# Transformer layer on eight cores: x loaded a second time, transposed, in place of 32 transposes on TensorE

**Trace summary.** The page is one execution under the profiler, slowest core; times in us unless marked ns, Lnnn a source line. Parts: engine busy times, 40 slices in busy tenths (PEclk is TensorE's granted clock), DMA queues, the critical chain, the costliest instruction groups (busy, mean ns, idle before and its releaser), DMA issues.

```text
span 566.2 us, 7206 instructions; the slowest of 8 cores (558.5 to 566.2 us)
## 1 busy us (share of the span) xinstructions
PE 335.4 (59%) x2642; PEld 203.1 (36%) x2642; DVE 173.0 (31%) x296; ACT 86.5 (15%) x186; POOL 206.9 (37%) x149
## 2 busy tenths in 40 slices
PE   2799999869999998975655000000000456566477
PEld 2777868649888875831012000000000000000022
DVE  0900611140322743100000765776777100000011
ACT  2533234233323322100011000000000000000001
POOL 0884657506214640000000153975499323230000
PEclk9899999898999999996575555555555755555569
DMA  8999999989969999999999999999999999999992
GB/s 230 340 341 338 337 343 320 323 279 333 343 205 328 363 303 308 335 336 344 348 341 309 347 342 343 344 340 311 335 343 347 341 342 336 323 342 346 333 351 102
DMA packets 27348, 182.82 MB, mean 323 GB/s; under 512 B 3313, under 2 KB 3857, under 8 KB 6321
## 3 DMA queue, kind: packets, MB, share of 16 engines
q1 hardware_dynamic: 17810, 114.97, 60.3%
q0 software_dynamic: 9216, 67.11, 35.0%
q10 hardware_dynamic: 288, 0.27, 0.3%
HBM read 182.09 MB, written 0.26 MB: 322 GB/s over the span
## 4 chain that ended last, share of the span: by engine, by line
DMA 52%; PE 31%; DVE 7%; issue 4%; POOL 3%; ACT 3%; DVEq 0%; ACTq 0%; POOLq 0%; SPq 0%
DMA later<-in_u,expert_index 16%; DMA later<-in_v,expert_index 15%; DMA ring<-in_w_k 9%; DMA ring<-in_w_query 9%; PE bank L883 5%; PE bank L1003 5%; PE bank L946 3%; PE bank L942 3%; PE bank L943 3%; PE bank L1027 3%; POOL w_lo L391 2%; DMA gains<-in_gains 2%; DVE later L845 2%; PE bank L1174 1%; DMA ring<-in_w_ki 1%
## 5 line engine op out<-in xcount | busy, mean ns | idle before, releaser
L1174 PE MATMUL bank<-later,work 128*32 128x512 f32 x160 | 36.6, 1015 | 156.7 <-DVE work L850 133.2
L391 POOL TENSOR_TENSOR w_lo<-ring,w_hi 128x512 fp32r<-128x512 f32 (+1 forms) x68 | 89.5, 1336 | 81.3 <-ACT w_hi L425 80.2
L883 PE MATMUL bank<-ring,own_t 128*32 128x512 f32 x448 | 66.9, 719 | 19.2 <-DMA ring<-in_w_query 15.1
L1174 PEld LDWEIGHTS bank<-later,work 128*32 128x32 f32 x160 | 4.8, 140 | 187.9 <-issue 187.9
L368 POOL DMA_INDIRECT later<-in_u,expert_index x20 | 39.2, 1959 | 89.0 <-DVE expert_index L834 65.5
L942 PE MATMUL bank<-x_hi,w_hi 128*128 128x256 f32 x256 | 67.0, 293 | 6.8 <-ACT w_hi L425 3.7
L943 PE MATMUL bank<-x_lo,w_hi 128*128 128x256 f32 x256 | 65.4, 287 | 0.3 <-issue 0.3
L942 PEld LDWEIGHTS bank<-x_hi,w_hi 128*128 128x128 f32 x256 | 50.2, 196 | 9.8 <-issue 9.7
L425 ACT ACTIVATE w_hi<-ring 128x512 fp32r<-128x512 f32 (+1 forms) x68 | 38.7, 611 | 89.2 <-DMA ring<-in_w_k 56.5
L845 DVE SCALAR_TENSOR_TENSOR later<-later,work 128x2048 f32<-128x2048 f32 x20 | 45.9, 2296 | 19.7 <-DMA later<-in_u,expert_index 19.5
L943 PEld LDWEIGHTS bank<-x_lo,w_hi 128*128 128x128 f32 x256 | 50.1, 196 | 0.1
(11 more groups left out here) (205 smaller groups left out, 346.0 us busy)
## 6 DMA issues: line engine op xcount, KB each, us to landing
ring<-in_w_k SPq DMA_DIRECT2D x16, 1024.0 KB, 20.2
ring<-in_w_q SPq DMA_DIRECT2D x16, 1024.0 KB, 20.9
ring<-in_w_query SPq DMA_DIRECT2D x16, 1024.0 KB, 24.2
ring<-in_w_out SPq DMA_DIRECT2D x15, 1024.0 KB, 14.7
ring<-in_w_v SPq DMA_DIRECT2D x10, 1024.0 KB, 18.5
ring<-in_w_gate SPq DMA_DIRECT2D x9, 1024.0 KB, 26.4
ring<-in_w_idx SPq DMA_DIRECT2D x16, 520.0 KB, 13.8
later<-in_w_v SPq DMA_DIRECT2D x5, 1024.0 KB, 13.4
```

What stands on the lines that cost most here:

```text
L391: nc.gpsimd.tensor_tensor(WL[:, u, 0:n], w, WH[:, u, 0:n].bitcast(F32), ALU.subtract).then_inc(lo_ready, 1)
L883: ins = mm(blocks(bank, b), lhsT, w[:, BW * b:BW * (b + 1)], start=first, stop=last)
L1174: ins = mm(blocks(PEERBANK, b), DG[:, g, :], PICKED[pick_slot(n)][:, BW * b:BW * (b + 1)], start=g == 0, stop=g == PICKS - 1)
```

**Old kernel.**

- time, median of 3 runs: 567.9 us (567.12 to 569.08)
- the profiled execution: its own time: 567.84 us
- its span, slowest core (3): 566.2 us; the 8 cores 558.5 to 566.2
- busy: PE / DVE / ACT / POOL: 335.4 / 173.0 / 86.5 / 206.9 us
- moved by DMA: 182.82 MB, mean 323 GB/s
- chain of waits, by kind: DMA 52%, PE 31%, DVE 7%, issue 4%, POOL 3%, ACT 3%

**Task.**

```python
def rms_norm(x, g):
    return x * lax.rsqrt(jnp.mean(x * x, axis=-1, keepdims=True) + EPS) * g

hn = rms_norm(h, norm_mix)                 # h = x at first
proj = hn @ w_in                           # q, k, v of 16 heads, indexer q, k, w
out_a = chunked_relpos_attention(qa, ka, va, rel_bias)      # 8 heads
out_b = dsa_attention(qb, kb, vb, qi, ki, wi)               # 8 heads, 64 picked keys
h = h + concatenate([out_a, out_b]) @ w_out
h = h + peer_ffn(rms_norm(h, norm_ffn), ...)   # gathers rows of expert_u and expert_v
h = h + sigmoid(rms_norm(h, norm_ple) @ ple_gate) * (p @ ple_proj)
```

**Patch.** x is also given to the kernel in transposed layout (`xt`, 2 x 1 MB) and loaded straight into `XG`, where VectorE multiplies it by the gain in place; the 32 transposes are gone. The token-ordered x is loaded ahead of the key tile of head 3, behind nine weight tiles. Its sums of squares follow later (ScalarE's after the key squares of head 2, GpSimd's inverse root after the parts of head 4), with their scratch area in the `yt` region; since `pos` is loaded into that region, SyncE waits for the variance before it issues `pos` and the key tile of head 5.

```diff
-    SQUARES, SQUARES1 = (cut(stage, (2 + j) * D, D) for j in range(2))
+    SQUARES, SQUARES1 = (cut(ytreg, j * D, D) for j in range(2))
...
             for kt in range(TT):
-                load(f"xtok{kt}", XTOK[:, kt, :], d["xtok"][:, kt, :])
-
-            late = {("k", 5): (("pos", POSI[0:ROT, :]),),
+                load(f"xt{kt}", XG[:, 4 * kt:4 * (kt + 1), :].rearrange("p f n -> p (f n)"), d["xt"][:, kt, :])
+
+            late = {("k", 3): tuple((f"xtok{kt}", XTOK[:, kt, :]) for kt in range(TT)),
+                    ("k", 5): (("pos", POSI[0:ROT, :]),),
...
+                if (kind, k) == ("k", 5):
+
+                    sp.wait_ge(varx_ready, 1)
                 for name, dst in late.get((kind, k), ()):
-                    load(name, dst, d[name])
+                    load(name, dst, d["xtok"][:, int(name[-1]), :] if name in ("xtok0", "xtok1") else d[name])
...
-                if h == 0:
+                if h == 4:
                     inv_sqrt(RSTDX, VARX, (varx_ready, 1), rstdx_ready)
...
-            act.wait_ge(loaded["xtok0"], 16)
-            act.wait_ge(ssq_ready, 1)
-            nc.scalar.activation(SQUARES, XTOK[:, 0, :], ACT.Square, accum_out=SSX[:, 0:1]).then_inc(ssx_ready, 1)
+
+            def token_squares():
+                act.wait_ge(loaded["xtok0"], 16)
+                act.wait_ge(ssq_ready, 1)
+                nc.scalar.activation(SQUARES, XTOK[:, 0, :], ACT.Square, accum_out=SSX[:, 0:1]).then_inc(ssx_ready, 1)
...
                 act.wait_ge(part_used, PARTS * (TURN[h] + 1))
-                if h == 0:
-                    act.wait_ge(varx_ready, 1)
...
             for h in range(7):
                 high_parts(h + 1)
                 key_squares(h)
+                if h == 2:
+                    token_squares()
...
                 c = 4 * (f % 4)
-                dve.wait_ge(x_tr, f + 1)
-                nc.vector.tensor_tensor(XG[:, f, :].rearrange("p (c t) -> p c t", c=4), ps[XBANK[f]][:, :].rearrange("p (c t) -> p c t", c=4),
+                dve.wait_ge(loaded[f"xt{f // 4}"], 16)
+                nc.vector.tensor_tensor(XG[:, f, :].rearrange("p (c t) -> p c t", c=4), XG[:, f, :].rearrange("p (c t) -> p c t", c=4),
                                         GMIX[:, c:c + 4].unsqueeze(2).broadcast_to([P, 4, P]), ALU.mult).then_inc(xg_ready, 1)
...
-            for f in range(2 * 4):
-                kt, c = f // 4, 4 * (f % 4)
-                if c == 0:
-                    pe.wait_ge(loaded[f"xtok{kt}"], 16)
-                if f == 7:
-                    pe.wait_ge(xg_ready, XBANK.index(XBANK[f]) + 1)
-                for j in range(4):
-                    ins = nc.tensor.transpose(ps[XBANK[f]][:, P * j:P * (j + 1)], XTOK[:, kt, P * (c + j):P * (c + j + 1)], IDENT)
-                ins.then_inc(x_tr, 1)
...
         "xtok": chunks(x),
+        "xt": c(x.reshape(TT, P, KC, P).transpose(3, 0, 2, 1).reshape(P, TT, KC * P)),
```

More of the change, by code:

```diff
@@ L257, in layer_kernel @@
     ps = [ctx.enter_context(nc.psum_tensor(f"bank{b}", [P, 512], F32)) for b in range(8)]
-    XBANK = (0, 1, 2, 3, 4, 5, 6, 2)
     SSBANK, ROTBANK = 6, 5
@@ L269, in layer_kernel @@
     xg_ready, xh_ready, xl_ready = sem("xg_ready"), sem("xh_ready"), [sem(f"xl_ready{kt}") for kt in range(TT)]
-    names = ("const gains xq xtok0 xtok1 pos adm bias gainf subk ple".split())
+    names = ("const gains xq xt0 xt1 xtok0 xtok1 pos adm bias gainf subk ple".split())
     loaded = {n: sem("loaded_" + n) for n in names}
@@ L274, in layer_kernel @@
     rspread_ready = sem("rspread_ready")
-    rstdx_ready, x_tr = sem("rstdx_ready"), sem("x_tr")
+    rstdx_ready = sem("rstdx_ready")
     adm_mm, adm_ready, ones_ready, gainf_mm = (sem(n) for n in ("adm_mm", "adm_ready", "ones_ready", "gainf_mm"))
```

**Estimate beforehand.** The prediction took the full weight stream as the bound: 567.9 us plus 6.1 us for 2 MB more at 3.06 us per MB, with nothing for the earlier start, the variance wait or later idle, gave 574.0 us, range 571.0 to 576.5.

**Outcome.** New time over old: 1.0115, so slower.

The changed kernel is slower: the ratio to the kernel before is 1.0115, 95% interval 1.0066 to 1.0164, so 568.1 us become about 574.6 us (1.0115 x 568.1). The plain median of its four runs, 578.9 us, isn't used: in two of them, the profiled one (583.35 us) among them, two cores of one die ran at a lower TensorE clock than the rest. The cores of die 1 were not touched by that.

What follows compares the result with a forecast made beforehand.

Steps and rivals of the forecast that it cites:

- What bounds the stretch from 42 to 70 us: the stream of weights, and not TensorE, which looked just as full: 42 to 70 us: full DMA stream, 335 GB/s, binds; if TensorE (27.80 of 28 us busy), 565.7 us; faster: chance 0.05.
- The size: two tiles at 3.06 us per MB, 6.1 us: Key tile of head 3 and all behind land 6.1 us later; head 8's at 99 instead of 92.93.
- The removed transposes start the key heads 2.2 us earlier, first matmul at about 19 us: Start: 32 transposes, 5.35 us of TensorE, and VectorE's 2.19 us wait go; first key matmul 21.20 to about 19 us.
- An earlier start is worth nothing at the end: First key heads: the gain of the earlier start ends at the next key tile that the stream brings.
- The wait for the variance holds the queue until about 57 us and costs nothing: Loads from head 5's tile on: held until about 57 us, some three tiles still outstanding; no cost.
- The later idle absorbs nothing: 160 to 180 us: the queue's idle (0.81 busy), made by slots freed late, moves along and absorbs nothing.
- The place behind nine tiles: Load queue: token-ordered x behind nine tiles, ahead of head 3's; first nine arrive no earlier, those behind 6.1 us later.

**Why the predicted time held, and which step of the prediction did not.**

The forecast was 574.0 us (571.0 to 576.5), slower; the measurement gives 1.0115 of 568.1, about 574.6 us. The main cause is the second reading of x: 2 MB more in a stream of loads that is already full. With the transposed x kept and the token-ordered x not loaded, the kernel took 0.998 of the kernel before (0.994 to 1.002), and the whole loss was gone.

- **What bounds the stretch from 42 to 70 us: the stream of weights, and not TensorE, which looked just as full.** Held. In the changed kernel the DMA share there is still 1.00 at 342 GB/s, while TensorE's busy time fell from 27.80 to 23.77 us on core 3 and on every other core too. That its matmuls could thin out while the stream could not tells which of the two set the pace. The Trainium skill, HBM Reference, Specifications (TRN2), says that with both cores of a pair streaming each gets "about the 358 GB/s share". The traces stay a little under that: 335 to 342 GB/s on these stretches with all eight cores loading.
- **The size: two tiles at 3.06 us per MB, 6.1 us.** Held. The tiles of heads 3, 4 and 8 were taken up 5.89, 5.74 and 6.02 us later on one core, head 9's 6.7 us later as the median of the cores; the time grew by 6.5 us, with an interval of 3.7 to 9.3. The kernel before with 2 MB added that nobody reads showed the same shift, 6.3 us at head 9, against the changed kernel without the token load. Its time grew by 2.0%, about twice as much. The rest lies between head 9's tile and the end of the attention, where its slowest core had a granted clock of 0.86 and needed 146.4 us, another core at 0.99 134.0 us. Where no core's mean clock is below 0.72, the size repeats on both other chips: 573.6 us for the kernel before and 579.5 for the changed kernel with its low parts put later on one, 574.2 and 579.8 for the changed kernel on the other (means of 7, 2, 5 and 1 executions).
- **The removed transposes start the key heads 2.2 us earlier, first matmul at about 19 us.** This step failed: it came at 21.71 us, later than the 21.20 of before. VectorE did start early, but its gain product now reads x from SBUF instead of PSUM, and alternated with GpSimd's low parts: eight products took 9.18 us. With GpSimd made to wait until they were done they took 5.11 us. The Trainium skill, SBUF — State Buffer, Who interferes with whom, states the rule: a VectorE instruction with two SBUF inputs contends with a GpSimd instruction that reads SBUF, one with at most one SBUF input and outside the two-port modes does not. The trace agrees on both sides, 9.18 us with two inputs there and 5.3 us before with one of them in PSUM, GpSimd's low parts beside them each time. The forecast should have looked at where the product's operand moved.
- **An earlier start is worth nothing at the end.** Held, and the failed step above did no harm for this reason. With GpSimd's low parts put behind the products the first key matmul came 3.4 us sooner after the first product, but head 9's tile was taken up at 114.5 us, as in the changed kernel (114.5, on another chip), and the time stayed at 1.017 of the kernel before.
- **The wait for the variance holds the queue until about 57 us and costs nothing.** Held: it ended at 57.0 us. Moved one head later, it let head 5's tile be issued 14 us earlier, and the tile still came 18.1 us behind head 3's, as in the changed kernel (18.2). The time of that variant, 1.0185, says nothing on this, as the move also brought the positions three tiles later: VectorE waited 18.8 us for them instead of 9.5, and TensorE 6.3 us for VectorE.
- **The later idle absorbs nothing.** Held as far as the scatter lets one see. The gap of the queue stood at 155 to 175 us on one core before (0.83 busy) and at 161 to 181 after (0.76 busy). In the profiled execution the median core was 6.7 us behind at head 9 and 5.2 at the end of the attention, so up to 1.5 us may have been made up between.
- **The place behind nine tiles.** With the token-ordered x in front of all weight tiles the kernel took 1.0106 of the kernel before, the changed kernel beside it 1.0110. In a full queue the order of the loads moved single arrivals (head 1's tile 33.8 instead of 26.8 us, median of the cores) and, within the intervals of 0.7 and 0.8%, not the end.

Left open: TensorE's clock. Behind the 12.73 us wait of ScalarE for head 3's tile it was granted 0.57 for 4 us, where the kernel before has 1.00, and the kernel before with 2 MB more had cores below 0.72 in all of its four executions, while beside it 7 of 13 of the kernel before had none. What this adds to the 6.1 us on the slowest core was not tested by itself.

**What to carry to other kernels.**

Where the DMA engines are busy all the time, price a change by its bytes first: here 1 MB cost about 3.1 us, and the removal of 32 transposes, 5.35 us of TensorE at the start, was worth nothing. TensorE was 99% busy from 42 to 70 us, and such a share doesn't make an engine the bound; look whether something waits for a load at the head of each unit of work. When an operand moves from PSUM to SBUF, look at what GpSimd reads at that time. And when a variant moves a wait, look at who needs the loads that move with it: here that alone made TensorE stand for 6.3 us.

**What the runs showed of the hardware.**

- VectorE's 128x512 float32 product with both inputs in SBUF took 0.64 us alone (5.11 us for eight) and came every 1.67 us beside GpSimd's subtraction of the same size; that one took 1.24 us (4.97 for four) beside products with one input in PSUM and 1.62 us (6.48 for four) beside those with both in SBUF. The two engines went one for one.
- After 9.25 us without a matmul the first key matmuls of the changed kernel started 0.21 us apart until about 25 us, and 0.12 us apart from then on, as at the 2.4 GHz level elsewhere; the granted clock of 21 to 25 us still reads 1.00 in the stretch view. In the kernel before, with the transposes just ahead, the first eight stood 0.12 us apart, but from 23.7 to 26.3 us its matmuls were 0.21 us apart as well, at a granted clock of 0.57 from 22.5 to 26 us. So with the transposes just ahead the slow stretch came later but wasn't absent; whether they caused that wasn't tested.
